# The second norm's gain and bias vectors, loaded among the first loads of the experts' outputs

**Profiler page.** The page is one execution under the profiler, slowest core; times in us unless marked ns, Lnnn a source line. Parts: engine busy times, 40 slices in busy tenths (PEclk is TensorE's granted clock), DMA queues, the critical chain, the costliest instruction groups (busy, mean ns, idle before and its releaser), DMA issues. The chain is left out here.

```text
span 1560.9 us, 18077 instructions
## 1 busy us (share of the span) xinstructions
PE 1378.8 (88%) x6480; PEld 727.4 (47%) x6480; DVE 465.4 (30%) x1170; ACT 357.6 (23%) x726; POOL 244.9 (16%) x372
## 2 busy tenths in 40 slices
PE   8997989988778898889999999999878787988897
PEld 7885873333223332326768657733323223332346
DVE  4445370000000010029669563700000001010085
ACT  4124021111011010114546781211101011010141
POOL 0004001111111111110003461011111111111100
PEclk9999989999999999999999999799999999999989
DMA  8130769999999999994501006599999999999941
GB/s 301 55 135 7 302 241 402 421 429 428 431 426 431 427 430 427 429 408 169 206 14 54 1 2 234 227 415 427 427 430 427 431 428 430 426 431 426 398 180 54
DMA packets 79367, 482.64 MB, mean 309 GB/s; under 512 B 18056, under 2 KB 20108, under 8 KB 46536
## 3 DMA queue, kind: packets, MB, share of 16 engines
q1 hardware_dynamic: 68632, 463.85, 71.7%
q0 software_dynamic: 10240, 16.82, 2.9%
q10 hardware_dynamic: 432, 1.11, 0.2%
HBM read 474.91 MB, written 23.59 MB: 319 GB/s over the span
## 5 line engine op out<-in xcount | busy, mean ns | idle before, releaser
L1044 PE MATMUL PS<-wide,w 128*64 128x512 f32 x1984 | 450.8, 602 | 50.5 <-ACT w L1063 29.0
L1058 PE MATMUL PS<-slim,w 128*64 128x512 f32 x992 | 241.1, 630 | 80.8 <-issue 79.3
L1044 PEld LDWEIGHTS PS<-wide,w 128*64 128x64 f32 x1984 | 139.8, 138 | 329.7 <-issue 245.8
L1058 PEld LDWEIGHTS PS<-slim,w 128*64 128x64 f32 x992 | 81.0, 143 | 235.3 <-issue 233.0
L1070 DVE TENSOR_TENSOR w<-w,PS 128x256 f32<-128x256 f32 x64 | 27.0, 421 | 536.6 <-ACT w L1067 536.6
L1067 ACT ACTIVATE w<-PS 128x256 f32<-128x256 f32 x64 | 24.6, 384 | 505.3 <-PE PS L1044 505.3
L1715 POOL COPY w<-w 128x1 uint32 (+1 forms) x62 | 11.3, 183 | 650.1 <-ACT w L1847 650.1
L1073 DVE COPY w<-PS 128x256 f32<-128x256 f32 x64 | 27.2, 425 | 288.4 <-PE PS L1051 288.4
L1847 ACT ACTIVATE w<-PS,w 128x512 f32<-128x512 f32 x62 | 42.6, 687 | 303.7 <-PE PS L1058 303.7
L1017 POOL DMA_INDIRECT w<-x_rows,w x64 | 67.7, 1058 | 147.3 <-DVE w L991 95.5
L1023 POOL DMA_INDIRECT y_rows<-w x62 | 63.8, 1029 | 55.0 <-POOL w L1715 55.0
(11 more groups left out here) (315 smaller groups left out, 1942.9 us busy)
## 6 DMA issues: line engine op xcount, KB each, us to landing
wide<-in_moe_w_gu SPq DMA_DIRECT2D x124, 2048.0 KB, 25.7
slim<-in_moe_w_down SPq DMA_DIRECT2D x62, 2048.0 KB, 26.4
w<-in_moe_w_gu SPq DMA_DIRECT2D x4, 2048.0 KB, 11.7
wide<-in_ple_w_gate SPq DMA_DIRECT2D x4, 2048.0 KB, 14.2
w<-in_ab_w_in SPq DMA_DIRECT2D x2, 2048.0 KB, 12.3
w_in<-in_ab_w_in SPq DMA_DIRECT2D x2, 2048.0 KB, 9.6
out_raw<-in_ab_w_out SPq DMA_DIRECT2D x2, 2048.0 KB, 11.2
XT<-in_moe_w_down SPq DMA_DIRECT2D x2, 2048.0 KB, 9.9
```

The costliest lines, as they stand in the source:

```text
L1044: m = pe.matmul(PS[u * SLOTS:(u + 1) * SLOTS, 2 + q, :], xeT[q][:, k, :], gu[k].rearrange("p (a u c) -> p a u c", a=2, u=2)[:, :, u, :], s ...
L1058: m = pe.matmul(PS[u * SLOTS:(u + 1) * SLOTS, 6 + q, :], gT[:, k, :], dn[k][:, u * NB:(u + 1) * NB], start=(k == 0), stop=(k == FF // P - 1))
```

**Old kernel.**

| what | value |
|---|---|
| median of 3 runs | 1556.29 us (1556.07 to 1557.44) |
| profiled execution, its own time | 1562.87 us |
| span of that execution | 1560.9 us |
| TensorE busy | 1378.8 us, 88% |
| VectorE busy | 465.4 us, 30% |
| DMA over the span | 482.64 MB, mean 309 GB/s |
| granted TensorE clock, mean | 0.971 |

**Reference program.**

```python
def layer_norm(x, g, b):
    xf = x.astype(jnp.float32)
    mu = xf.mean(-1, keepdims=True)
    var = jnp.square(xf - mu).mean(-1, keepdims=True)
    return ((xf - mu) * lax.rsqrt(var + LN_EPS) * g + b).astype(x.dtype)
...
for i in range(DEPTH):                       # DEPTH = 2
    ...                                      # h: retention and pooling (i = 0), sparse attention (i = 1)
    x = layer_norm(ALPHA * x + h.astype(x.dtype), ln1_g[i], ln1_b[i])
    m = hierarchical_moe(x, ...)             # 32 experts, top 2 of one group, w_gu 1024x1024, w_down 512x1024
    x = layer_norm(ALPHA * x + m, ln2_g[i], ln2_b[i])
    x = x + jax.nn.sigmoid(x @ ple_w_gate[i]) * (p[i] @ ple_w_proj[i])
```

**Modification.** The two loads leave `route`. `Injection.sp` now issues the gain vector behind tile 0's two loads of experts' outputs, and the bias vector behind tile 1's, ahead of the gate weights' first half. VectorE's wait for both moves from ahead of tile 0 to behind its sums and statistics.

```diff
@@ route, on_sp
                 load_third_dn(sp, l)
-                load_ln(sp, A["ln2_g"][l], A["ln2_b"][l], s_ln)
@@ Injection.sp
                 for t in range(T):
                     for j, Y in enumerate((Y0, Y1)):
                         sp.dma_start(Y[:, t, :], y_tok[j, t * P:(t + 1) * P, :]).then_inc(self.s_y[t], 16)
+                    if t < 2:
+                        vector, of = ((ln_g, "ln2_g"), (ln_b, "ln2_b"))[t]
+                        sp.dma_start(vector[:, :], A[of][self.l].partition_broadcast(P)).then_inc(s_ln, 16)
                     if t in (1, 3):
                         c = t // 2
                         sp.dma_start(WG[c], ...)
@@ Injection.dve
                 norm = self.norm
-                dve.wait_ge(s_ln, 64 * self.l + 64)
                 def normalise(t):
                     ...
                     for c in range(2):
                         norm.dve_stats(dve, own, t, c)
+                    if t == 0:
+                        dve.wait_ge(s_ln, 64 * self.l + 64)
                     norm.dve_tile(dve, own, t, self.s_part if t == 0 else None)
```

**Predicted.** The prediction took spare DMA time in the experts' stream and at the layer's end to decide: 1556.3 - 2.4 (layer 1's stream) + 2.6 (1.3 us at each layer's end) = 1556.5 us, range 1553.3 to 1559.2 us.

**Effect.** New time over old: 1.0043, so close to no change.

The changed kernel took 1564.99 us (median of 5, 1561.32 to 1566.39) against 1556.65 us for the kernel before (median of 5, 1556.07 to 1559.22): ratio 1.0043, interval 1.0028 to 1.0058. Timed again in a later comparison it was 1563.93 against 1557.45 us: ratio 1.0039, 1.0025 to 1.0053. So the change costs 6.5 to 8.3 us, where 0.2 us was forecast.

The account below looks back on a forecast made before the run.

Parts of the forecast that it names:

- From there through TensorE without a gap: Layer's end: path runs from tile 1's outputs landing through TensorE; gain vector ahead delays it 1.3 us a layer, 1.75 at most.
- strongest case for slower: Layer 1's saving also lost to TensorE-paced buffers, each layer's end paying 1.75 us: 1559.8 us; slower by over 0.2%: chance 0.11.
- Layer 0's stream gains nothing: Layer 0's experts: stream already short near its start, loads waiting for TensorE to free buffers; draining sooner gains nothing.
- Layer 1's stream gains 2.4 us: Layer 1's experts: DMA has no time to spare, so taking 1.05 MB out at 429 GB/s ends the stage 2.4 us earlier.
- That is hidden: Layer's end: bias vector may hold VectorE for a microsecond, hidden because TensorE turns the first tile only at 1498.36.
- a slack of 6.9 us: Layer 1's end: VectorE finished the first tile at 1491.45, TensorE came to turn it only at 1498.36.
- Gate weights have similar slack: Layer's end: gate weights, like the bias vector, can land later without cost; no separate size given.

**Why the prediction was wrong.**

**The main cause of the outcome.** Tile 1's expert outputs land later, because the gain vector is issued ahead of them, and TensorE waits for them and then runs its mixes, the products that bring the experts' outputs together, partly at half clock (1.2 instead of 2.4 GHz). Loading the gain vector a second time at that place, with nothing taken out of the weight stream, made the kernel before 7.4 us slower (1564.70 against 1557.32 us); the change itself costs 6.5 to 8.3 us. Keeping TensorE at work with unread products through its two waits took the changed kernel from 1563.93 us to 1560.45, although the mix that waits for tile 1 started no earlier (10.23 and 11.09 us behind the first load of the outputs, against 9.92 and 10.66). So about half of the 6.5 us is the clock. The rest is put down to the wait, less what the shorter weight stream of layer 1 gives back; that division was not measured.

**"From there through TensorE without a gap": the step that failed.** The prediction read the landing of tile 1's outputs as the path's start, and moved all that lies behind it by the delay, 1.3 us a layer and 1.75 at most. The delay was mis-sized a little: tile 1 landed 10.62 us behind the first load of the outputs instead of 8.54, 2.1 us in layer 1, and in layer 0 TensorE waited 1.5 us where it had not waited at all. The larger error was to keep the length of what follows. With the granted clock down to 0.71 and 0.65 in windows of 4 us behind the two waits, and to 0.50 in a second trace, a pair of mix products took 2.03 us instead of 1.12. From the first load of the outputs to the first gate product the changed kernel took 20.05 and 20.74 us in one trace and 21.77 and 21.79 in another, against 16.6 (layer 0 of the kernel before) and 17.3 (layer 1 of the kernel with the vectors loaded earlier) at full clock: 3.4 to 5.2 us a layer instead of 1.3. The forecast's strongest case for slower, 1559.8 us, lacked the clock too and stayed 4 to 5 us short; it lay outside the forecast's own range, which ended at 1559.2.

The Trainium skill, in "TensorE: Matmul & The Clock Gate", section "HAM oscillation — how this bites in real kernels", tells of this mechanism, a DMA wait behind which the next products start at the lower clock. These traces agree that the clock falls behind such a wait, in both layers of both profiled executions of the changed kernel. They differ in two things, and the measurement decides: the waits of 1.46 to 2.60 us are shorter than those of the page's example, and in three of the four cases the first pair of products behind the wait still ran at full clock (1.12 us) before the next ran at half.

**The row was there, and misread.** In the profile before, the mixes of layer 1 ran at half clock for some 10 us:

```profile
1486.35 1.70 PE L1346 MATMUL PS<-w 64*128 64x512 f32 x2 [0.64 <-DMA slim<-y_rows]
1487.98 2.07 PE L1349 MATMUL PS<-w,ident 128*128 128x512 f32 x2
```

A window of it, with the granted clock at 0.50:

```profile
1490.00:1494.00 4.00, 4.00 (x6) 0.99 (x5) 1.41 (x2) 0.00 (x0) 0.00 (x0) 0.50 1.03 421
```

From the first load of the outputs to the first gate product that stretch was 21.96 us long where another kernel with the same end took 17.27. That execution took 1562.87 us, 6 us above the kernel's median. The prediction took its layer 1 for the normal case, and so did not see that the end of a layer is a place where the clock falls.

**Layer 0's stream gains nothing: right.** The experts' stage took 460.11 us before and 460.61 after, with a wider gap in the DMA rate (221 GB/s in a window that had 355).

**Layer 1's stream gains 2.4 us: right in the traces at their best, not in the time.** Three traces of kernels with the vectors moved to the layer's end had this stage 3.5 to 3.9 us shorter (459.90, 460.26, 460.37 against 463.84). In the second trace of the changed kernel it was 463.62. There TensorE was at half clock 12 us behind the start of the stage, the next buffer's load was issued 2.3 us later, and the DMA rate fell to 227 GB/s for 4 us, where the other trace had 424. Over the stage's first 96 us the missing transfers come to 2.3 us, of the 3.7 us between the two traces. The mechanism of the prediction for layer 0, a queue that has less to do while TensorE frees buffers late, so seems to apply to layer 1 as well when the clock falls at the wrong place; that the two vectors had been a cushion there is the reading of these traces and was not tried by itself. With the vectors moved out of the stream to a place ahead of it, and the layer's end left alone, the kernel took 1557.83 against 1557.32 us, no gain. That place was not free, though: the DMA share was 1.00 there, and TensorE had its first gathered rows 1.2 us later in layer 0 and 1.0 us later in layer 1. From its first product with the up weights on, layer 1's experts took 2.4 us less in that trace (461.63 against 464.04 us), which is the forecast's figure.

**"That is hidden", of VectorE's wait for the bias vector: right, but with less to spare than was read.** The wait was at most 0.1 us in one trace and 0.30 and 1.17 us in the other, and TensorE turned the tile later than VectorE finished it in both. The forecast read a slack of 6.9 us from the layer in which TensorE ran at half clock; in the trace of the kernel with the vectors loaded earlier, at full clock, it is 2.0 us (1490.79 to 1492.78).

**"Gate weights have similar slack": true in the changed kernel only because TensorE came to them late.** There it waits for none of them. With both vectors behind tile 1 TensorE hardly waits for that tile, yet the kernel still took 1560.61 us: it then waits 0.78 and 2.08 us for the gate weights in layer 0 and 1.40 us in layer 1. The extra 1 MiB stands ahead of them in any case. The second half also goes out at 9.64 instead of 6.20 us behind the first load of the outputs, one issue of SyncE having taken 3.92 us, but the DMA engines kept a share of 0.94 or more meanwhile, and that late issue is not shown to be the cause. The Trainium skill, in "DMA: Bandwidth & Descriptors", section "Queues, rings and completion order", says that each DMA engine takes the descriptors of a ring in order; the traces agree, as each place of the vectors delays what stands behind it: tile 1's outputs by 2.1 us when the gain vector is ahead of them, and the gate weights when both are.

**What stays open.** How often the kernel before falls to half clock at a layer's end was not settled: the same unread products put into it made it 4.5 us slower (1561.93 us), as they delay its second mix where it has no wait. Why layer 1's stage gained 3.9 us and not 2.4 in the best traces was not tried either. Neither was the bias vector alone at its new place.

**What to carry to other kernels.**

A load moved out of a saturated stream was worth its transfer time here only where the stream did not run dry. Its new place must not stand ahead of the first thing that an engine waits for, even for half a MiB, and whether that place is idle has to be read from the DMA share: the early one was taken for idle and had 1.00. Where TensorE already has short waits, price a further microsecond of wait with the half-clock stretch behind it: here it doubled the cost or more. Before taking one trace as the base, compare its own time with the median, and a stage with its twin in the other layer.

**What the runs showed of the hardware.**

- A 512 KiB load that repeats one row of 4 KiB on all 128 partitions, ahead of two loads of 512 KiB, moved the landing of those by 2.1 us in layer 1. At 429 GB/s it would be 1.2 us. The DMA rate was 335 GB/s in the 8 us from 1478 to 1486, which makes 1.6 us, but the kernel before had 338 in the same stretch; the rest is open.
- The clock fell to half in the mixes behind all six waits for tile 1's outputs that lasted 1.46 us or more (up to 3.33 us). Behind two shorter ones, 0.64 and 0.74 us, it fell once. Behind waits for gate weights it fell after 2.08 us, and not after 0.50, 0.78 and 1.40 us.
- With both vectors behind tile 1, SyncE's issue of one 512 KiB load took 3.92 us behind seven loads of together 5 MiB issued within 3.6 us, against 0.33 us for the first of them.
- A stretch of half clock early in the weight stream (0.57 over 4 us) left the DMA rate at 418 GB/s there and then; the stream ran short 24 us later, at 227 GB/s for 4 us.
